# A network of two blocks on one core: five norms summed tile by tile, their output handed on block by block, the result stored in halves

## The chip, the cores and the metric

The kernel is written in Bass (direct instructions and semaphores for each engine) for one Trainium2 chip and runs on one of its cores. The metric is the device time of one execution in microseconds, lower is better. A core has five engines that run their own instruction streams and meet at semaphores: TensorE (PE, matrix products into the accumulation memory PSUM), VectorE (DVE), ScalarE (ACT), GpSimd (POOL) and SyncE (SP). The last two here mostly issue transfers.

## The reference

256 tokens with 1024 features pass through a first block (a chunked delta rule beside causal attention, then a gated feed-forward part) and a second one of two layers, each with a mixer and a lookup of 16 experts of 16384 per head. Between the parts stand norms over the features:

```python
def rmsnorm(x, g):
    xf = x.astype(jnp.float32)
    xf = xf * lax.rsqrt(jnp.mean(xf * xf, axis=-1, keepdims=True) + EPS)
    return (xf * g.astype(jnp.float32)).astype(x.dtype)
...
def _modulate(h, shift, scale):
    return h * (1.0 + scale) + shift
...
        x = x + jnp.einsum("bsd,de->bse", merged, w_out[l])
        h = rmsnorm(x, norm_ffn_g[l])
        u = causal_dwconv(jnp.einsum("bsd,df->bsf", h, w_up[l]), conv_ffn_w[l])
...
        x = x + g1 * y_x
        x = x + g2 * _peer(_modulate(_rmsnorm(x, norm2_g[i]), sh2, sc2),
                           peer_w_q[i], peer_keys[i], peer_u[i], peer_v[i])
```

Everything is float32, and in float32 one matmul of the program shows as two in the trace.

## The kernel before

Features lie on the partitions: `X[:, k, 0:S]` holds feature block k (128 of 1024 features) of the 256 tokens (S), eight blocks in all. The second half of X holds the context tokens. Weights stream from HBM through `ring`, four slots of 128x1024 (512 KB). SP fills a slot when the tile three before it has begun (`slot_begun`), so a product's first tile releases the weights of its fourth.

A dense product is `linear(tiles, kt, rhs, n)` on PE: per output tile, kt matmuls add up in PSUM bank t % 2, then `lin_ready` is raised. VectorE or ScalarE takes the tile out and raises `lin_free`, for which the tile after next waits. Products of at least eight tiles run in a hardware loop of four tiles unless something is to be issued between them (`between`). `parted` is a product whose first two tiles are plain and whose other tiles use input and weights split into a high and a low part: ScalarE writes the high part (`UPI[:, :, 0]`, one copy over all eight blocks), VectorE subtracts for the low part, and both then do the same for each tile's weights. VectorE frees a tile's bank with its last convolution tap.

A norm is done in four steps, each over all eight blocks: ScalarE squares the blocks in one instruction (`squares`), PE multiplies them with a matrix of ones and adds up (`rowsum`, L621, eight matmuls), VectorE scales, adds EPS and takes the reciprocal (`inv_var`, L1825 and L1826, `var`), ScalarE takes the square root (`root`, L1378, `rstd`), and VectorE multiplies (L1832 with a gain, L2260 without). ScalarE must load a table of functions before the root (ACT_TABLE_LOAD). After that the next product begins, when `normed` says that all eight blocks are there. Five such norms are touched:

- place 1: at the program's start, before the first product (`parted(QT_, 0)`)
- place 2: after the output product of the first block (`linear(8, 8, MG, S)`, added to X at L2029), before the up product of the feed-forward part (`parted(FT, ...)`). When it is normed, POOL also loads the parameters of the state space mixer (L411 to L414, 1.0, 1.0, 0.1 and 0.5 MB)
- place 3: after the product of the first mixer (512 columns, added at L2415), before the queries of `peer(0, 0)`, the first expert part
- place 4: after the second product of the second mixer (added at L2531), before the queries of `peer(2, 0)`
- place 5: the final norm, after which SP stores the result (1 MB)

In `peer` the input gets a scale and a shift too: `given` multiplies all blocks by the root's factor (L2260) and then applies scale and shift to each on VectorE (L2262). The norm of the second layer's first part, between places 3 and 4, isn't touched. There, ScalarE already applies scale and shift block by block (L1729) behind VectorE's multiplications (L2438), and the product (L1280) starts with the first block.

## Time and profile before

| | us |
|---|---|
| median of 3 runs | 4147.46 |
| lowest and highest | 4146.97, 4153.78 |
| the profiled execution | 4167.71 |
| its span, first to last instruction | 4165.8 |
| PE busy in the span | 3972.9 (95%) |
| DVE, ACT busy | 2830.0 (68%), 1561.0 (37%) |

Times within one profile are counted from the span's start. A busy share is an average over stages with different limits, so what a wait costs is read where it stands.

### The profile page before, as it was taken

The page shows a single profiled execution, that of the slowest core. Times are in us where ns is not written, and L with a number is a line of the kernel's source. Part 1 is how long each engine was busy: PE and PEld are TensorE (multiplying, and loading weights), DVE is VectorE, ACT ScalarE, POOL GpSimd, SP SyncE. Part 2 cuts the span into 40 slices and gives each one's busy share as a digit, 9 for nine tenths or more (in the row PEclk, how much of TensorE's full clock was granted, in tenths as well). Part 3 has the DMA queues.
Part 4 walks back from the last instruction along what each step waited for, and adds up shares of the span by engine and source line. Part 5 has one row for each costly group of instructions (what it writes and reads, how often), then busy time and mean ns, then how long its engine had stood idle before and what let it go on. Part 6 is the DMA issues. An engine that isn't in the chain of part 4 may idle for free.

```text
span 4165.8 us, 62175 instructions
## 1 busy us (share of the span) xinstructions
PE 3972.9 (95%) x21266; PEld 3270.8 (79%) x21266; DVE 2830.0 (68%) x5136; ACT 1561.0 (37%) x2399; POOL 83.3 (2%) x92
## 2 busy tenths in 40 slices
PE   7899889899899999999999999999978999999998
PEld 7697789454767888888888888888756888888886
DVE  6342366695698777777699777777472797777776
ACT  5201042231138444444218444444321065444443
POOL 0000000000000000000000000000400000000000
PEclk9899999899999999999999999999968999999999
DMA  5213355575453666666652666666663535666664
GB/s 177 73 46 101 106 168 162 163 242 175 148 166 121 188 188 190 188 189 187 201 162 74 195 188 189 189 188 207 161 217 123 185 92 160 189 187 191 187 190 136
DMA packets 209751, 686.41 MB, mean 165 GB/s; under 512 B 36528, under 2 KB 46784, under 8 KB 208464
## 3 DMA queue, kind: packets, MB, share of 16 engines
q1 hardware_dynamic: 173584, 627.88, 48.7%
q0 software_dynamic: 11712, 47.29, 3.7%
q10 hardware_dynamic: 24320, 9.37, 0.9%
q8 instruction: 93, 1.52, 0.2%
q14 instruction: 42, 0.34, 0.0%
HBM read 659.36 MB, written 24.05 MB: 164 GB/s over the span
## 4 chain that ended last, share of the span: by engine, by line
PE 90%; DVE 6%; ACT 2%; DMA 1%; issue 1%; SPq 0%; DVEq 0%; ACTq 0%
PE psum L1011 25%; PE psum L997 16%; PE psum L999 8%; PE psum L1077 7%; PE psum L591 6%; PE psum L637 4%; PE psum L1113 4%; PE psum L661 4%; PE psum L1209 3%; PE psum L884 1%; PE psum L621 1%; DMA ring<-in_w 1%; PE psum L976 1%; PE psum L1269 1%; PE psum L1064 1%; PE psum L1280 1%
## 5 line engine op out<-in xcount | busy, mean ns | idle before, releaser
L1011 PE MATMUL psum<-rows_split_odd,coef_split 128*128 128x512 f32 x2400 | 589.4, 395 | 2.1 <-DVE rows_split_odd L2210 1.1
L2215 DVE TENSOR_REDUCE work<-psum 128x256 f32<-128x512 f32 x356 | 246.3, 692 | 502.1 <-PE psum L999 502.1
L1011 PE MATMUL psum<-rows_split,coef_split 128*128 128x512 f32 x2208 | 532.1, 390 | 0.3 <-issue 0.3
L1011 PEld LDWEIGHTS psum<-rows_split_odd,coef_split 128*128 128x128 f32 x2400 | 436.7, 188 | 104.1 <-issue 4.8
L997 PE MATMUL psum<-input_split,rows_split 128*128 128x512 f32 x1424 | 508.2, 397 | 1.2 <-DVE rows_split L2210 1.2
L997 PE MATMUL psum<-input_split,rows_split_odd 128*128 128x512 f32 x1424 | 504.3, 393 | 0.0
L1538 ACT ACTIVATE work<-work 128x256 f32<-128x256 f32 x356 | 149.0, 419 | 855.2 <-DVE work L2215 855.2
L1011 PEld LDWEIGHTS psum<-rows_split,coef_split 128*128 128x128 f32 x2208 | 402.1, 188 | 81.7 <-issue 0.8
L2210 DVE TENSOR_TENSOR rows_split_odd<-ring,rows_split_odd 128x1024 fp32r<-128x1024 f32 x378 | 460.2, 1218 | 6.0 <-ACT rows_split_odd L1354 6.0
L1354 ACT ACTIVATE rows_split_odd<-ring 128x1024 fp32r<-128x1024 f32 x378 | 398.5, 1055 | 164.2 <-PE psum L1011 161.0
L2210 DVE TENSOR_TENSOR rows_split<-ring,rows_split 128x1024 fp32r<-128x1024 f32 x362 | 440.5, 1217 | 4.5 <-ACT rows_split L1354 4.5
L1354 ACT ACTIVATE rows_split<-ring 128x1024 fp32r<-128x1024 f32 x362 | 381.4, 1054 | 133.7 <-PE psum L1011 129.4
L999 PE MATMUL psum<-input_split,rows_split_odd 128*128 128x256 f32 x1424 | 400.7, 281 | 0.0
L1354 ACT ACTIVATE arena<-psum 128x256 f32 (+6 forms) x265 | 197.6, 750 | 538.8 <-PE psum L1077 348.1
L999 PE MATMUL psum<-input_split,rows_split 128*128 128x256 f32 x1424 | 399.4, 280 | 0.0
L1077 PE MATMUL psum<-arena,ring 128*128 128x256 f32 x1536 | 341.0, 383 | 15.9 <-DVE arena L2262 15.9
L1077 PEld LDWEIGHTS psum<-arena,ring 128*128 128x128 f32 x1536 | 293.6, 192 | 56.6 <-DVE arena L2262 16.7
L997 PEld LDWEIGHTS psum<-input_split,rows_split 128*128 128x128 f32 x1424 | 267.5, 188 | 65.3 <-ACT arena L1354 1.4
L997 PEld LDWEIGHTS psum<-input_split,rows_split_odd 128*128 128x128 f32 x1424 | 267.4, 188 | 61.1
L999 PEld LDWEIGHTS psum<-input_split,rows_split_odd 128*128 128x128 f32 x1424 | 268.5, 189 | 7.9
L999 PEld LDWEIGHTS psum<-input_split,rows_split 128*128 128x128 f32 x1424 | 268.5, 189 | 6.9
L591 PE MATMUL psum<-arena,ring 128*128 128x256 f32 (+1 forms) x992 | 247.2, 412 | 6.4 <-DVE arena L2022 2.4
(408 smaller groups left out, 5101.5 us busy)
## 6 DMA issues: line engine op xcount, KB each, us to landing
ring<-in_w SPq DMA_DIRECT2D x420, 512.0 KB, 3.6
ring<-in_u SPq DMA_DIRECT2D x384, 512.0 KB, 3.6
ring<-in_v SPq DMA_DIRECT2D x384, 512.0 KB, 3.5
scratch_inj<-stage ACTq DMA_DIRECT2D x16, 512.0 KB, 5.6
arena<-scratch_inj POOLq DMA_DIRECT2D x7, 1024.0 KB, 7.6
scratch_cm<-work POOLq DMA_DIRECT2D x8, 512.0 KB, 5.5
scratch_cm<-arena POOLq DMA_DIRECT2D x8, 512.0 KB, 6.3
arena<-scratch_parked POOLq DMA_DIRECT2D x4, 1024.0 KB, 9.2
```

Of the source, the lines that this page charges most:

```text
L591: last = mm(bank(t % 2)[0:m, 0:n], ring[:, (w0 + s // 8) % RING, (s % 8) * P:(s % 8) * P + m], rhs[:, k, 0:n], start=(k == 0), stop=(k == ...
L637: last = mm(bank(t % 2)[:, 0:S], UPR[:, t % 3, w, P * k:P * k + P], UPI[:, k, x, :], start=(k == 0 and w == 0 and x == 0), stop=(k == 7 an ...
L661: ins = mm(bank(t % 2)[:, 0:S], ring[:, (w0 + s // 8) % RING, (s % 8) * P:(s % 8) * P + P], rhs[:, k, 0:S], start=(k == 0), stop=(k == kt ...
L997: mm(bank(b), SPL[b][:, 0, 0, P * k:P * k + P], HR[:, k, :, :], start=(k == 0), stop=False, skip_group_check=True)
L999: last = mm(bank(b)[:, 0:S], SPL[b][:, 0, 1, P * k:P * k + P], HR[:, k, 0, :], start=False, stop=(k == 7), skip_group_check=True)
L1011: last = mm(bank(2 + 2 * i + f), CFR[:, b, c, P * i:P * i + P], parts[:, v, 512 * f:512 * f + 512], start=(first and c == 0 and v == 0), s ...
L1077: last = mm(bank(t % 2)[:, 0:S], ring[:, L.slots % RING, k * P:k * P + P], HT[:, k, :], start=(k == 0), stop=(k == 7))
L1113: last = mm(PS(1024 * b + P * t, P), EB[:, b, t, :], EA[:, b, t, :], start=(t % 4 == 0), stop=True, skip_group_check=True)
L1354: copy = lambda o, i: f(o, i, ACT.Copy)
L1538: f(AC[:, b, :], AC[:, b, :], ACT.Gelu_apprx_tanh).then_inc(sem("gelu_done"), 1)
L2210: tt(parts[:, 1, :], ring[:, w % RING, :], parts[:, 0, :].bitcast(F32), ALU.subtract)\
L2215: dve.tensor_reduce(AC[:, b, :], bank(b).rearrange("p (x t) -> p t x", x=2), AX, ALU.add)\
```

## The change

The five norms are taken apart into blocks. Each square is an instruction of its own. Where a product stands in front (places 2, 3 and 4), `squares_behind` squares a block as soon as its tile has been added to X, and `sum_part` adds it up on PE between the product's tiles, one tile behind. The last two sums follow after the product. VectorE raises `normed` for each block, and the next product waits for block k before its k-th matmul. In `peer` VectorE multiplies block by block and ScalarE applies scale and shift (`inputs_shifted`). The result is stored in two halves. The sum of place 3 moves to bank 6, so the product in front now waits for the last evacuations of that bank after its first tile. Helper lines shift: `sum_part`'s matmul is L628, the plain `rowsum` stays L621.

```diff
-            pool.wait_ge(sem("normed"), 2)
+            pool.wait_ge(sem("normed"), 2 * KD_)
...
-            sp.wait_ge(sem("result_ready"), 1)
-            load(io["out"], out_t, "result_stored")
-            sp.wait_ge(sem("result_stored"), 16)
+            for k in (0, 4):
+                sp.wait_ge(sem("result_ready"), k // 4 + 1)
+                load(io["out"][:, k:k + 4], out_t[:, k:k + 4], "result_stored")
+            sp.wait_ge(sem("result_stored"), 32)
...
+            def sum_part(src, k, b=7, per=1):
+
+                if k % per == 0:
+                    L.take("squares")
+                last = mm(bank(b)[:, 0:S], ones, src[:, k, 0:S], start=(k == 0), stop=(k == 7))
+                if k == 7:
+                    L.mark(last, "rowsum")
+
             pe.wait_ge(sem("inputs_loaded"), 64)
 
-            rowsum(SQX, 8, S)
-            L.take("normed")
+            for k in range(KD_):
+                sum_part(SQX, k)
             def parted(tiles, seen):
 
-                linear(PLAIN, 8, H, S)
+                linear(PLAIN, 8, H, S, part=lambda k: L.take("normed"))
...
-            linear(8, 8, MG, S)
-
-            rowsum(SQX, 8, S)
-            L.take("normed")
+            linear(8, 8, MG, S, between=lambda t: sum_part(SQX, t - 1) if t else None)
+            sum_part(SQX, 7)
             parted(FT, QT_ - PLAIN + 1)
...
+                        if t == 0 and p != 1:
+                            L.take("inputs_shifted")
...
+            def behind(t):
+
+                if t == 0:
+                    last_rows(16)
+                    pe.wait_ge(sem("inj_evacuated"), NPREP)
+                    pe.wait_ge(sem("lags_evacuated"), NPREP)
+                else:
+                    sum_part(SQC, t - 1, b=6)
+
+            linear(8, 8, Z, 512, between=behind, part=lambda k: L.take("gated"))
+            sum_part(SQC, 7, b=6)
             peer(0, 0)
...
-            linear(8, 8, YT, S)
+            linear(8, 8, YT, S, between=lambda t: sum_part(SQC, t - 1) if t else None)
+            sum_part(SQC, 7)
             pe.wait_ge(sem("rows_added"), 5)
             peer(2, 0)
-            rowsum(SQX, 8, S)
+            for k in range(KD_):
+                sum_part(SQX, k, per=4)
...
-            norm(X[:, :, 0:S], SQX, None)
+            for k in range(KD_):
+                L.mark(f(SQX[:, k, :], X[:, k, 0:S], ACT.Square), "squares")
+            root(R1[:, 0:S], R2[:, 0:S])
+
+            def squares_behind(dst):
+
+                for t in range(8):
+                    act.wait_ge(sem("lin_free"), L.lin + t + 1)
+                    L.mark(f(dst[:, t, :], X[:, t, 0:S], ACT.Square), "squares")
+                L.lin += 8
...
                 if p != 1:
-                    L.mark(f(SQX2[:, :, 0:S], X[:, :, 0:S], ACT.Square), "squares")
+                    root(R1[:, 0:S], R2[:, 0:S])
+                    for k in range(KD_):
+                        L.take("inputs_scaled")
+                        L.mark(f(HT[:, k, :], HT[:, k, :], ACT.Identity, scale=SA[:, 0 if p == 0 else 1, 1, k, 0:1],
+                                 bias=MOD[:, 0 if p == 0 else 1, 24 + k, 0:1]), "inputs_shifted")
                     if p == 0:
                         L.mark(f(SQC, X[:, :, S:2 * S], ACT.Square), "squares")
-                    root(R1[:, 0:S], R2[:, 0:S])
...
+            for d in (0, 4):
+                L.take("acc_evacuated")
+                L.mark(f(SQX[:, d:d + 4, :], XT[:, d:d + 4, :], ACT.Square), "squares")
+            root(R1[:, 0:S], R2[:, 0:S])
...
+            def norm_input(name):
+
+                inv_var(1.0 / D, bank(7)[:, 0:S], R1[:, 0:S])
+                for k in range(KD_):
+                    L.mark(stt(H[:, k, 0:S], X[:, k, 0:S], col(name, k), R2[:, 0:S], ALU.mult, ALU.mult), "normed")
...
-                    inv_var(1.0 / D, bank(7)[:, 0:S], R1[:, 0:S])
-                    L.give(given(HT, 0, R2[:, 0:S]), "normed")
+                    inv_var(1.0 / D, bank(6 if p == 0 else 7)[:, 0:S], R1[:, 0:S])
+                    for k in range(KD_):
+                        L.mark(tt(HT[:, k, :], X[:, k, 0:S], R2[:, 0:S], ALU.mult), "inputs_scaled")
+                    dve.wait_ge(sem("inputs_shifted"), (24 if p == 0 else 48))
```

How the order on the engines moves is shown at two places. On PE at place 2, before (L591 is a matmul of a product, L621 a sum, the branches are the loop):

```order
L591 MATMUL psum<-arena,ring 128x256 x32
L606 UNCONDITIONAL_BRANCH
L591 MATMUL psum<-arena,ring 128x256 x32
L606 REGISTER_ALU
L606 COMPARE_AND_BRANCH
L621 MATMUL psum<-arena,small 128x256 x8
L591 MATMUL psum<-H,ring 128x256 x16
```

And now, after the first product's loop (L628 is `sum_part`; the pair of one sum and eight matmuls comes five times between the first row and the last sums, of which two stand here):

```order
L591 MATMUL psum<-arena,ring 128x256 x16
L628 MATMUL psum<-arena,small 128x256
L591 MATMUL psum<-arena,ring 128x256 x8
L628 MATMUL psum<-arena,small 128x256
L591 MATMUL psum<-arena,ring 128x256 x8
L628 MATMUL psum<-arena,small 128x256 x2
L591 MATMUL psum<-H,ring 128x256 x16
```

Six of the eight sums now stand between tiles of the product, the loop is written out, and two sums remain behind it.

On ACT at place 2, with what each row waits for, before (the Square over all blocks, the table load, the root, the copy of UPI):

```order
L1373 ACTIVATE arena<-X 128x2048 [waits lin_free,probs_evacuated]
L1378 ACT_TABLE_LOAD [waits var]
L1378 ACTIVATE work<-work 128x256 [waits squares]
L1354 ACTIVATE up_input<-H 128x8x256 [waits normed,rstd]
L1354 ACTIVATE up_rows<-ring 128x1024 [waits slot_loaded0]
```

And now:

```order
L1406 ACTIVATE arena<-X 128x256 [waits lin_free,probs_evacuated]
L1406 ACTIVATE arena<-X 128x256 [waits lin_free] x7
L1394 ACT_TABLE_LOAD
L1394 ACTIVATE work<-work 128x256 [waits var]
L1370 ACTIVATE up_input<-H 128x8x256 [waits normed,rstd]
L1370 ACTIVATE up_rows<-ring 128x1024 [waits slot_loaded0]
```

The Square is eight rows, each behind its own tile, and the table load no longer carries the wait for the variance, which has moved to the root.

## Rows read from the trace of the kernel before

**Rows 1.** The page: the chain that ended last, by engine, shares of the span

```profile
PE 90%; DVE 6%; ACT 2%; DMA 1%; issue 1%; SPq 0%; DVEq 0%; ACTq 0%
```

**Rows 2.** Timeline, PE: the product at place 2, and sums behind a matmul

```profile
502.48 27.89 PE L591 MATMUL psum<-arena,ring 128*128 128x256 f32 x128 [1.34 <-DVE arena L2026]
...
1073.97 3.62 PE L621 MATMUL psum<-arena,small 128*128 128x256 f32 x16
```

**Rows 3.** Timeline, place 2: start us, us, instruction [idle before <-releaser]

```profile
531.05 1.91 ACT L1373 ACTIVATE arena<-X 128x2048 f32<-128x2048 f32 x1 [71.03 <-DVE X L2029]
...
538.53 0.43 DVE L1825 TENSOR_SCALAR work<-psum 128x256 f32<-128x256 f32 x1 [7.57 <-PE psum L621]
...
540.82 1.28 ACT L1378 ACT_TABLE_LOAD   x1 [7.86 <-DVE work L1826]
542.12 0.42 ACT L1378 ACTIVATE work<-work 128x256 f32<-128x256 f32 x1
542.64 3.26 DVE L1832 SCALAR_TENSOR_TENSOR H<-X,small,work 128x256 f32<-128x256 f32 x8 [1.90 <-ACT work L1378]
545.96 9.53 PE L591 MATMUL psum<-H,ring 128*128 128x256 f32 x32 [7.54 <-DVE H L1832]
...
559.99 12.29 PE L637 MATMUL psum<-up_input,up_rows 128*128 128x256 f32 x99 [1.65 <-DVE arena L1861]
```

**Rows 4.** Windows at place 2: us, busy per engine, PEclk, DMA share, GB/s

```profile
533.00:538.50 5.50, 5.41 (x16) 4.14 (x16) 0.00 (x0) 0.00 (x0) 0.00 (x0) 0.69 0.00 0
...
540.00:541.00 1.00, 0.00 (x0) 0.00 (x0) 0.74 (x1) 0.18 (x1) 0.00 (x0) 0.76 0.00 0
...
550.00:557.00 7.00, 7.00 (x39) 6.31 (x38) 2.40 (x4) 0.77 (x2) 0.00 (x0) 0.95 1.01 411
```

**Rows 5.** The chain that ended last, behind place 2: start us, us, what

```profile
547.36 9.33 DMA ring<-in_w
```

**Rows 6.** Timeline, place 1

```profile
19.07 6.67 PE L621 MATMUL psum<-arena,small 128*128 128x256 f32 x16 [19.07 <-ACT arena L1373]
...
33.19 9.90 PE L591 MATMUL psum<-H,ring 128*128 128x256 f32 x32 [7.45 <-DVE H L1832]
...
37.45 1.22 DVE L1853 TENSOR_TENSOR up_rows<-ring,up_rows 128x1024 fp32r<-128x1024 f32 x1
...
40.19 1.52 DVE L1861 SCALAR_TENSOR_TENSOR arena<-psum,small,arena 128x255 f32<-128x255 f32 x3 [1.51 <-ACT arena L1406]
...
42.74 2.50 PE L637 MATMUL psum<-up_input,up_rows 128*128 128x256 f32 x18
```

**Rows 7.** Timeline, places 3 and 4: the Squares, the sums taken up, a product

```profile
1051.24 1.91 ACT L1581 ACTIVATE arena<-X 128x2048 f32<-128x2048 f32 x1 [56.14 <-DVE X L2415]
...
1060.11 0.42 DVE L1825 TENSOR_SCALAR work<-psum 128x256 f32<-128x256 f32 x1 [9.25 <-PE psum L621]
...
3208.34 1.91 ACT L1581 ACTIVATE arena<-X 128x2048 f32<-128x2048 f32 x1 [29.49 <-DVE X L2531]
...
3217.24 0.42 DVE L1825 TENSOR_SCALAR work<-psum 128x256 f32<-128x256 f32 x1 [8.99 <-PE psum L621]
...
3225.06 20.06 PE L1077 MATMUL psum<-arena,ring 128*128 128x256 f32 x80 [7.93 <-DVE arena L2262]
```

**Rows 8.** Timeline, the untouched norm between places 3 and 4

```profile
2953.05 0.42 DVE L1825 TENSOR_SCALAR work<-psum 128x256 f32<-128x256 f32 x1 [1.11 <-PE psum L621]
...
2956.34 4.04 ACT L1729 ACTIVATE H<-H,tail 128x256 f32<-128x256 f32 x8 [0.62 <-DVE H L2438]
2957.08 18.08 PE L1280 MATMUL psum<-H,ring 128*128 128x256 f32 x81 [0.69 <-ACT H L1729]
```

**Rows 9.** Timeline, place 5: the last blocks, the sums, the store

```profile
4143.59 3.23 DVE L2338 SCALAR_TENSOR_TENSOR arena<-psum,tail,arena 128x256 f32<-128x256 f32 x8 [1.33 <-PE psum L1042]
...
4148.96 5.09 PE L621 MATMUL psum<-arena,small 128*128 128x256 f32 x16 [4.62 <-ACT arena L1373]
...
4161.55 0.34 SPq L489 DMA_DIRECT2D out_x<-arena  x1
```

More of the change, by code:

```diff
@@ L280, in build @@
         SQF = A(0, 8, S)
-        SQX2 = A(0, 8, 2 * S)
         Z = A(0, 16, 512)
@@ L1049, in peer @@
                     pe.wait_ge(sem("x_back"), 16)
-                else:
-                    rowsum(SQX2, 8, S)
-                    L.take("normed")
                 l0 = L.lin
@@ L1217, in _ @@
             L.slots += 48
-            linear(8, 8, Z, 512, between=lambda t: None if t else last_rows(16), part=lambda k: L.take("gated"))
-            pe.wait_ge(sem("inj_evacuated"), NPREP)
-            pe.wait_ge(sem("lags_evacuated"), NPREP)
+            def behind(t):
[7 more added lines that the diff above has]
+            sum_part(SQC, 7, b=6)
             peer(0, 0)
@@ L1390, in input_high @@
             def input_high(norms):
-                act.wait_ge(sem("normed"), norms)
+                act.wait_ge(sem("normed"), norms * KD_)
                 copy(UPI[:, :, 0, :], H[:, :, 0:S]).then_inc(sem("parts_high"), 1)
@@ L1479, in _ @@
                 L.give(copy(PT[:, h, :], PS(1024, 4, 512)[:, :, 0:384]), "probs_evacuated")
-            others(24)
-            act.wait_ge(sem("lin_free"), L.lin)
-            norm(X[:, :, 0:S], SQX, None)
+            others(16)
+            squares_behind(SQX)
+            root(R1[:, 0:S], R2[:, 0:S])
             input_high(2)
@@ L1716, in _ @@
             L.lin += 16
-            others(8)
-            act.wait_ge(sem("lin_free"), L.lin)
+            squares_behind(SQC)
             peer(0, 0)
@@ L1795, in _ @@
             evacuate(8, lambda t, ps: f(SG[:, t, :], ps[:, 0:S], ACT.Sigmoid))
-            others(8)
-            act.wait_ge(sem("lin_free"), L.lin)
+            squares_behind(SQC)
             peer(2, 0)
-            L.take("acc_evacuated")
-            L.take("acc_evacuated")
-            norm(XT, SQX, None)
+            for d in (0, 4):
+                L.take("acc_evacuated")
+                L.mark(f(SQX[:, d:d + 4, :], XT[:, d:d + 4, :], ACT.Square), "squares")
+            root(R1[:, 0:S], R2[:, 0:S])
         @block.vector
@@ L1841, in _ @@
             cp(CSP[:, :, 0:2], CS).then_inc(sem("modulation_operands"), 1)
-            L.give(norm(X[:, :, 0:S], col("norm_mix", 0, 8), H[:, :, 0:S], 8, 1.0 / D), "normed")
+            def norm_input(name):
+                inv_var(1.0 / D, bank(7)[:, 0:S], R1[:, 0:S])
+                for k in range(KD_):
+                    L.mark(stt(H[:, k, 0:S], X[:, k, 0:S], col(name, k), R2[:, 0:S], ALU.mult, ALU.mult), "normed")
+            norm_input("norm_mix")
             def input_low(seen):
@@ L2030, in _ @@
             evacuate(8, add_x, 0)
-            L.give(norm(X[:, :, 0:S], col("norm_ffn", 0, 8), H[:, :, 0:S], 8, 1.0 / D), "normed")
+            norm_input("norm_ffn")
             seen = QT_ - PLAIN + 1
@@ L2438, in _ @@
                     L.mark(tt(H[:, k, r], x[:, k, :], R2[:, r], ALU.mult), "inputs_scaled")
-            dve.wait_ge(sem("inputs_scaled"), 3 * KD_)
+            dve.wait_ge(sem("inputs_scaled"), 4 * KD_)
             L.do(dve.memset(CSP, 0.0))
@@ L2534, in _ @@
             peer(2, 1, 0, 0)
-            L.give(norm(XT, col("final", 0, 8), out_t, 8, 1.0 / D), "result_ready")
+            inv_var(1.0 / D, bank(7)[:, 0:S], R1[:, 0:S])
+            for k in range(KD_):
+                ins = stt(out_t[:, k, :], XT[:, k, :], col("final", k), R2[:, 0:S], ALU.mult, ALU.mult)
+                if k % 4 == 3:
+                    L.mark(ins, "result_ready")
 _row, FIRST_ROW = SEGS["q0"][0], []
```

## The prediction

> **What bounds the kernel now.** I read four views. First the page's chain that ended last, to see whose time an edit must shorten: TensorE holds 90% of it, VectorE 6%, ScalarE 2% [rows 1]. So work taken off TensorE's chain counts, and so does each stretch in which TensorE stands still for the other two. Then the timeline around each of the five norms that the diff touches, which shows such stretches. At place 2 TensorE ends the product at 530.37 us (502.48 + 27.89) [rows 2], waits for one Square over all eight tiles (531.05), adds them up, and waits again until 545.96 while the sum is turned into a factor and all eight blocks are multiplied [rows 3]. From 530.37 to 545.96 nothing but the sums runs on it: 5.41 of 15.6 us. Third, the windows: while it sums, the granted clock is 0.69 of full, so it fell from 2.4 to 1.2 GHz after TensorE had stood idle, rose while it summed and fell again in the next wait, at about 540.5 (0.76 from 540 to 541) [rows 4]. So even the sums ran slowly: eight take 6.67 us at place 1 [rows 6] against 3.62 us where TensorE had worked right before [rows 2]. Fourth, the chain of waits behind place 2 holds a weight load of 9.33 us [rows 5].
>
> **A sum inside a product.** The product runs 64 matmuls in 27.89 us with no gap, 0.436 us each [rows 2]. A sum is a matmul of the same size, so seven cost 3.05 us, and the eighth alone 3.62 − 3.05 = 0.57 us from start to result. Sums 0 to 5 stand between tiles and push the end of the product back by 6 × 0.436 = 2.6 us; sum 6 runs while the last tile is evacuated and squared. It doesn't wait for its square: at place 2 the Square could start 0.68 us after a tile's end (531.05 − 530.37), and one of 256 columns takes 0.42 us, as the square root of the same size does [rows 3]; a tile lasts 3.49 us. ScalarE stood idle for 71.03 us before that Square, so the seven early squares cost nothing; without that cover they would add 7 × 0.42 us.
>
> After the last tile there remain one Square (0.42), one sum (0.57) and two handovers of 0.1 (as from the root, 542.12 + 0.42, to the first multiplication at 542.64 [rows 3]): 1.2 us. So VectorE takes the sum up at the old start of the big Square + 2.6 + 1.2:
> - place 2: 531.05 + 3.8 = 534.85, before 538.53 [rows 3]: 3.7 us earlier
> - place 3: 1051.24 + 3.8 = 1055.05, before 1060.11 [rows 7]: 5.05
> - place 4: 3208.34 + 3.8 = 3212.15, before 3217.24 [rows 7]: 5.1
>
> At place 1 no product stands in front. TensorE starts on the first square instead of the eighth, after 0.42 instead of 1.91 us, and goes on at its 0.83 us a sum [rows 6]: 1.5 us.
>
> **The table load.** At places 1, 2 and 5 ScalarE's load of the square root's table began only when the variance was there (540.82, and 1.28 us later the root) [rows 3]. In the order of before this load carries that wait; in the changed one it carries none, because squares are only counted now and not waited for. Places 3 and 4 already had it so. It then runs under the sums: 1.28 us each at places 1, 2 and 5. The Trainium skill ("ScalarE: Activation LUTs", What ACT_TABLE_LOAD costs) puts a switch of tables at 1.28 us of load plus 1.38 us of drain. By that, as an estimate, three places would give 8.0 us instead of 3.8 and the time would be 4104. The trace shows the root at 542.12, 0.02 us after the load's end [rows 3]. No drain stands between them, so the sum takes 1.28 and the rule gets no chance of its own.
>
> **Normed input block by block.** At places 1 and 2 eight multiplications take 3.26 us [rows 3]; the next product now starts behind the first, 7 × 0.4 = 2.8 us earlier. At places 3 and 4 VectorE did one multiplication over all tiles and eight scale-and-shifts; now it does eight multiplications and ScalarE scales and shifts behind it. The trace has this very pipeline in another norm: the sum is taken up at 2953.05 and the product starts at 2957.08, 4.03 us [rows 8], against 7.82 us at place 4 (3217.24 to 3225.06) [rows 7]: 3.8 us, and as much at place 3, where the code is the same. TensorE stays idle for about 4 us in front of these products, so I let the first tiles run at 1.2 GHz as before. At place 3 the Square of the context half (1.9 us) moves behind ScalarE's eight blocks, which take 4.04 us [rows 8] from 0.6 us after the root; it ends 6.5 us after the root. The first tile, 1.4 us and eight matmuls at 0.83 us, ends later, so the Square is hidden.
>
> What might eat the 2.8 us is the work behind it: the split input (UPI) still waits for all eight blocks. Take the eighth block's end (33.1 at place 1) as zero. The third tile waited for TensorE and began at 9.6 (42.74) [rows 6]. Now TensorE reaches it at 6.8. It also needs the bank of the first tile: VectorE is done with the splits at 5.5 (37.45 + 1.22) and then has the first tile's three taps before it, 1.52 us [rows 6], which makes about 7.1. So 2.5 us survive at this tile, and as TensorE had to wait once more for taps behind it, I leave the term at 2.8, with 1.5 as the lower bound if ScalarE's order of work holds it up.
>
> **The weight load at place 2.** Tile 0's first matmul releases the load of the fourth tile's weights. Before, that load was issued at 547.36, behind POOL's SSM loads (2.6 MB, released by the last normed block), at a DMA share of 1.01 and 411 GB/s [rows 4], and it took 9.33 us [rows 5]; TensorE idled 1.65 us before the fourth tile at 559.99 [rows 3]. Now it is issued 2.8 us sooner, about 1.7 us ahead of POOL's first load, and ought to land within some 4 us. The fifth tile's weights then share with POOL, but are wanted only about 10 us after the last block, when 3.2 MB at 411 GB/s have landed. I take 1.6 us; bounds 0 and 1.65.
>
> **Place 5.** The squares go in two halves as VectorE finishes them. The first four can be summed from about 4146.5, the rest from 4148.2, ready at 4150.15 if the clock is still high, against 4154.05 (4148.96 + 5.09) [rows 9]: 3.9 us. At 1.2 GHz throughout (6.67 us) it would be 0.9. TensorE begins after some 2.2 us of idling instead of 4.62 [rows 9], so I take 3.9. Table load: 1.28. The store of 1 MB took 4.25 us from its issue at 4161.55 [rows 9] to the end of the span; the second half is 0.5 MB of which the first is gone: about 1 us, bounds 0 and 1.5.
>
> **Sum.** Place 1: 1.5 + 1.3 + 2.8 = 5.6. Place 2: 3.7 + 1.3 + 2.8 + 1.6 = 9.4. Place 3: 5.05 + 3.8 = 8.85. Place 4: 5.1 + 3.8 = 8.9. Place 5: 3.9 + 1.3 + 1 = 6.2. Together 38.9 us, so 4167.7 − 38.9 = 4128.8 for the profiled execution. That one lies 20 us above the median of the runs shown; from the median it makes 4108.6. Nothing behind the places runs to a clock of its own: the weights stream on release by TensorE, so the rest should move forward whole.
>
> **The rivals.**
> - Short: the waits come back in part. The fifth tile's load at place 2 is late instead of the fourth's, the sums at place 5 run at 1.2 GHz, place 1 keeps 1.5 of 2.8: about 1.6 + 3 + 1.3 + 2 us lost (the last for places 3 and 4, if ScalarE's pipeline starts later than the row's): 31 us, 4117. For it: DMA stood at its ceiling there.
> - Long: gaps of 3.5 to 4 us no longer bring the clock down, and the next products start at 2.4 GHz. That saves up to 2.7 us per place on the first tile, most of it capped by VectorE and ScalarE: 45 us, 4102. Against it: at place 2 the clock fell at 540.5, only 2.1 us after the sums' end [rows 4].
> - Slower: TensorE, made to wait for squares between tiles, drops to 1.2 GHz inside the three products. They last 27.9 us at places 2 and 4 and, by the same pace for twice the columns, 49 us at place 3 (56 × 0.87): about 105 us. At half speed they would take 105 us more, less the 39 won: 4214. It decides from 39 us of product at the low clock. Against it: a square is ready 1.2 us after its tile, and TensorE looks for it 3.5 us after.
> - No change: the next stages are bound by weights, and what is won waits there. At places 1, 3 and 4 the ring is full when the product starts. 4147.
>
> **Chances.** Forecast 0.64, short 0.16, long 0.14, no change 0.03, slower 0.03. The forecast's own range is 4104 to 4114; with short and long, and the runs' own scatter of a few us, 4099 to 4121. A measurement of this kernel can tell about 0.2%, 8 us: faster 0.94, same 0.03, slower 0.03.
>
> **What would show it.** In the profile after: single sums of about 0.43 us between tiles, at a clock of 1.00; about 1.2 us from the last Square's start to the variance's first step; table loads that end before the reciprocal does; the product's first matmul right behind the first normed block; the up product's fourth tile not waiting for DMA; two stores at the end. I'd be wrong if TensorE's idle time between tiles of these products grew, if the fifth tile waited as long as the fourth had, or if the clock in the products fell.

## The result, and the profile after

| | kernel before | changed kernel |
|---|---|---|
| median of this comparison, us | 4148.51 (4 executions, 4146.97 to 4153.78) | 4126.46 (4 executions, 4116.85 to 4129.57) |
| profiled execution, its span, us | 4167.71, 4165.8 | 4129.57, 4127.8 |
| mean granted clock of the profiled execution | 0.970 | 0.976 |

The ratio is 0.9941, with an interval from 0.9922 to 0.9959: faster, by 22 us between the medians. I had predicted 4109 (4099 to 4121). The sign was right; the time lies 5 us above the range and 17.5 above the value. Yet the profiled executions lie 38.1 us apart, and the sum had said 38.9. Both facts have to be explained.

The chain that ended last, by engine, answers to [rows 1]: TensorE holds one per cent more, and there is as little else in it.

```profile
PE 91%; DVE 6%; DMA 1%; ACT 1%; issue 1%; SPq 0%; DVEq 0%; ACTq 0%
```

Where the 38 us went can be read by laying the instructions of VectorE and TensorE of the two traces side by side, and noting how much sooner each starts:

| from, before (us) | to, before (us) | sooner at its end, us | gained in it | the sum said |
|---|---|---|---|---|
| start | 42.74, third tile at place 1 | 6.4 | 6.4 | 5.6 |
| 502.48, product at place 2 | 680.13, end of the up product | 11.6 | 5.2 | 9.4 |
| 1001.47 | 1077.69, behind place 3 | 23.5 | 9.5 | 8.85 |
| 3178.91 | 3247.01, behind place 4 | 33.6 | 9.4 | 8.9 |
| 4137.94, last expert | end | 38.0 | 4.3 | 6.2 |
| all other stretches | | | 3.2 | 0 |

The five places give 34.8. The last row is no work of the change: it is steps of 1 to 2.5 us of either sign, in stages where the granted clock of the two executions differs (0.76 from 763 to 815 us before, 0.84 in the same stage of the changed kernel).

**Place 2**, the timeline of the changed kernel, answers to [rows 3]:

```profile
526.37 0.59 PE L628 MATMUL psum<-arena,small 128*128 128x256 f32 x2
...
527.15 0.42 ACT L1406 ACTIVATE arena<-X 128x256 f32<-128x256 f32 x1 [3.47 <-DVE X L2064]
527.58 1.28 ACT L1394 ACT_TABLE_LOAD   x1
...
527.62 0.70 PE L628 MATMUL psum<-arena,small 128*128 128x256 f32 x2 [0.65 <-ACT arena L1406]
528.42 0.42 DVE L1852 TENSOR_SCALAR work<-psum 128x256 f32<-128x256 f32 x1 [1.31 <-PE psum L628]
...
531.20 3.26 DVE L1874 SCALAR_TENSOR_TENSOR H<-X,small,work 128x256 f32<-128x256 f32 x8 [0.56 <-ACT work L1394]
531.79 9.77 PE L591 MATMUL psum<-H,ring 128*128 128x256 f32 x32 [3.47 <-issue]
...
546.61 1.06 ACT L1370 ACTIVATE up_rows<-ring 128x1024 fp32r<-128x1024 f32 x1 [2.81 <-DMA ring<-in_w]
...
549.89 6.32 PE L645 MATMUL psum<-up_input,up_rows 128*128 128x256 f32 x38 [2.59 <-DVE arena L1896]
```

Up to the product everything came as worked out. From the last Square to the variance it takes 1.27 us, the table load lies under the sum and the first steps of the variance, and the product starts 0.59 us behind the start of the first normed block. From the start of the product in front (now 496.05) VectorE takes up the sum at 32.37 us, before 36.05: 3.68, predicted 3.7. Then the bottom two rows: ScalarE waits 2.81 us for weights and TensorE 2.59 for what VectorE makes of them. It is the fifth tile; the fourth no longer waits. The prediction had named this as a sign of being wrong, a fifth tile that waits as long as the fourth had: 2.59 us for 1.65. The chain that ended last shows that load, where before it held the fourth tile's of 9.33 us [rows 5]:

```profile
538.71 7.88 DMA ring<-in_w
```

The windows (us, busy time of PE, PEld, DVE, ACT and POOL, granted clock, DMA share, GB/s) show the clock as in [rows 4], lower after the gap in front of the product:

```profile
524.00:528.00 4.00, 3.35 (x16) 2.57 (x14) 0.42 (x1) 0.84 (x2) 0.00 (x0) 1.00 0.44 131
528.00:532.00 4.00, 0.53 (x3) 0.24 (x2) 2.98 (x5) 1.28 (x2) 0.00 (x0) 0.79 0.00 0
532.00:536.00 4.00, 4.00 (x10) 3.16 (x11) 2.45 (x7) 1.45 (x1) 1.24 (x3) 0.50 0.42 126
```

**Place 4** answers to [rows 7]; place 3 reads the same:

```profile
3187.08 0.70 PE L628 MATMUL psum<-arena,small 128*128 128x256 f32 x2 [1.52 <-ACT arena L1406]
3187.89 0.42 DVE L1852 TENSOR_SCALAR work<-psum 128x256 f32<-128x256 f32 x1 [1.31 <-PE psum L628]
...
3191.18 4.04 ACT L1609 ACTIVATE arena<-arena,tail 128x256 f32<-128x256 f32 x8 [0.62 <-DVE arena L2304]
...
3191.92 12.44 PE L1082 MATMUL psum<-arena,ring 128*128 128x256 f32 x47 [4.14 <-ACT arena L1609]
```

From the variance to the product it is 4.03 us, the very figure of [rows 8].

**Place 5** answers to [rows 9]; the last line is from the windows:

```profile
4109.89 3.23 DVE L2375 SCALAR_TENSOR_TENSOR arena<-psum,tail,arena 128x256 f32<-128x256 f32 x8 [1.33 <-PE psum L1048]
4111.58 1.06 ACT L1827 ACTIVATE arena<-arena 128x1024 f32<-128x1024 f32 x1 [3.22 <-DVE arena L2375]
...
4113.22 5.38 PE L628 MATMUL psum<-arena,small 128*128 128x256 f32 x16 [2.57 <-DVE arena L2375]
...
4118.71 0.43 DVE L1852 TENSOR_SCALAR work<-psum 128x256 f32<-128x256 f32 x1 [5.59 <-PE psum L628]
```

```profile
4114.00:4116.00 2.00, 2.00 (x7) 1.62 (x6) 0.00 (x0) 1.49 (x2) 0.00 (x0) 0.57 0.00 0
```

The first half's Square is done at 4112.64, but TensorE starts at 4113.22, and its releaser is VectorE: at the end of `peer` it still waits for all eight additions. Then it sums at 0.57 of full clock, which is not so in every execution (see the second profile below). So much for the traces; why the medians lie 22 us apart and not 38 they don't tell.

### The profile page after: what moved, and what is told of

Read it like the earlier page. It is cut to its first block, busy times and chain, and to the rows that moved or that the text cites. A ratio compares the mean times of both kernels' runs of the same rounds, so it can differ in the third digit from the quotient of the medians.

```text
span 4127.8 us, 62206 instructions
## 1 busy us (share of the span) xinstructions
PE 3958.7 (96%) x21266; PEld 3263.7 (79%) x21266; DVE 2825.2 (68%) x5134; ACT 1573.8 (38%) x2444; POOL 83.3 (2%) x92
## 4 chain that ended last, share of the span: by engine, by line
PE 91%; DVE 6%; DMA 1%; ACT 1%; issue 1%; SPq 0%; DVEq 0%; ACTq 0%
PE psum L1017 26%; PE psum L1003 16%; PE psum L1005 8%; PE psum L1082 7%; PE psum L591 6%; PE psum L1118 4%; PE psum L645 4%; PE psum L669 4%; PE psum L1214 3%; PE psum L890 1%; PE psum L982 1%; PE psum L1283 1%; PE psum L1067 1%; DMA ring<-in_w 1%; PE psum L1294 1%
## 5 line engine op out<-in xcount | busy, mean ns | idle before, releaser
L591 PE MATMUL psum<-arena,ring 128*128 128x256 f32 (+1 forms) x992 | 249.8, 411 | 7.4 <-DVE arena L2057 2.4
```

Of the source, the lines that this page charges most:

```text
L591: last = mm(bank(t % 2)[0:m, 0:n], ring[:, (w0 + s // 8) % RING, (s % 8) * P:(s % 8) * P + m], rhs[:, k, 0:n], start=(k == 0), stop=(k == ...
```

## The experiments

**Both kernels again, without an edit.**

> The kernel before, unchanged, so that a second profile of it stands beside its times. Ratio 1.000 within 0.003. Theory A (the five places are worth the 38 us that the two profiles show, and the first profiled execution of before held some 20 us of loss outside them): the new profile shows the five stretches as long as before (15.6 us from the product's end to the next product at place 2, 18.0 at place 3, 18.3 at place 4) and is about 15 to 20 us shorter somewhere else. Theory B (in ordinary executions the clock costs less at the five places, so that they are worth only some 22 us): the new profile is shorter by 15 to 20 us at the five places themselves.

> The changed kernel, unchanged, in five rounds. Ratio 0.9925 to 0.996 by what was measured so far. Theory A: its profile agrees with the first one at the five places within 1 us each, and whatever makes its runs differ by 13 us lies outside them. Theory B: the same, but the runs differ at the five places.

The kernel before gave 4156.30 (12 executions, 4147.61 to 4166.97) beside 4159.99 (18 executions, 4145.17 to 4167.94): ratio 0.9993, interval 0.9979 to 1.0008. The changed kernel gave 4123.89 (6 executions, 4116.90 to 4132.51), ratio 0.9921, interval 0.9902 to 0.9940: 32 to 36 us faster. The times of the kernel before fall into two groups. Of its 47 executions ahead of e9, all told, 26 lie from 4143.73 to 4154.30 (mean 4150.9) and 21 from 4159.48 to 4168.66 (mean 4164.0), with none between. My base, the median of three, was from the lower group; the execution whose profile I had read, 4167.71, is from the upper one. Both groups are nearly equal in number, so as far as the record shows it was chance that all four executions of the first comparison fell into the lower one.

The new profile of the kernel before fell into the upper group too (4162.97), so it could not show where the groups part. The one of the changed kernel agrees with the first to within 1 us at places 1 to 4, but not at place 5:

```profile
4105.84 3.23 DVE L2375 SCALAR_TENSOR_TENSOR arena<-psum,tail,arena 128x256 f32<-128x256 f32 x8 [1.33 <-PE psum L1048]
...
4109.17 3.69 PE L628 MATMUL psum<-arena,small 128*128 128x256 f32 x16 [2.57 <-DVE arena L2375]
...
4112.97 0.42 DVE L1852 TENSOR_SCALAR work<-psum 128x256 f32<-128x256 f32 x1 [3.90 <-PE psum L628]
```

```profile
4110.00:4112.00 2.00, 2.00 (x11) 1.77 (x10) 0.00 (x0) 1.44 (x2) 0.00 (x0) 1.00 0.00 0
```

Behind the same stop of 2.57 us the eight sums run at a clock of 1.00 and take 3.69 us instead of 5.38. Place 5 is 1.7 us shorter for it, with nothing changed in the program.

**Places 3 and 4 alone.** The changed kernel with the edits of places 1, 2 and 5 taken back; in the queries' norms all stays:

```diff
-            for k in range(KD_):
-                sum_part(SQX, k)
+            rowsum(SQX, 8, S)
+            L.take("normed")
...
-            linear(8, 8, MG, S, between=lambda t: sum_part(SQX, t - 1) if t else None)
-            sum_part(SQX, 7)
+            linear(8, 8, MG, S)
+            rowsum(SQX, 8, S)
+            L.take("normed")
...
-                sum_part(SQX, k, per=4)
+            rowsum(SQX, 8, S)
```

> Only places 3 and 4 changed (sums in the two products, input of the queries block by block), places 1, 2 and 5 as before. Theory A: the two stretches shrink by 9.5 and 9.4 us as in the profile after, so the time falls by 17 to 19 us, ratio 0.9955. Theory B: about half of that, 8 to 11 us, ratio 0.9977.

4138.55 (7 executions), ratio 0.9957, interval 0.9941 to 0.9972: about 18 us by the ratio. The times alone don't decide between the theories, since the base is of two groups: from the lower group of the same comparison (8 executions, mean 4151.6) it is 13 us. The trace does. Beside the first profile of the kernel before, places 3 and 4 are 9.9 and 9.6 us shorter in it, beside the third one (e8) 7.5 and 9.6.

**GpSimd's loads later and earlier.** The fifth tile's weights were late at place 2. In e4 GpSimd's loads wait until eight more tiles have begun; in e5 three of the four go out during the squares and the last after the sums.

```diff
# e4
-            pool.wait_ge(sem("normed"), 2 * KD_)
+            pool.wait_ge(sem("conv_begun"), QT_ + 8)
# e5
-            pool.wait_ge(sem("normed"), 2 * KD_)
+            pool.wait_ge(sem("squares"), KD_ + 4)
             pool.dma_start(RAW, io["ssm_b"]).then_inc(sem("ssm_loaded"), 16)
-            pool.dma_start(RAWC, io["ssm_c"]).then_inc(sem("ssm_loaded"), 16)
...
+            pool.wait_ge(sem("rowsum"), 5)
+            pool.dma_start(RAWC, io["ssm_c"]).then_inc(sem("ssm_loaded"), 16)
```

> The changed kernel with POOL's four SSM loads at place 2 held back until the ninth tile of the up product is tapped, so that they no longer run beside the fourth and fifth tile's weights. If the fifth tile waits only for DMA (2.59 us of idling before it in the profile after), the stretch from the up product's first matmul to its fifth tile falls from 18.1 to about 15.5 us, and the time is 2 to 3 us under the changed kernel's, ratio to before 0.990 to 0.9935. Rival: another tile's load waits later, when the held-back loads run, and the time stays that of the changed kernel.

> The changed kernel with GpSimd's four loads for the state-space stage issued earlier than in it: three once four of the eight squares of the norm before the FFN up product are taken, the fourth once their sums are done. Theory A (the gain missing at that norm is the wait of the fifth tile for its weights, because GpSimd's loads run beside them): the idle 2.59 us ahead of the fifth tile falls under 0.5 us and the chain no longer shows the load of ring<-in_w of 7.88 us there; from the last sum of the norm to the end of the fifth tile the stretch is 2 to 3 us shorter, nothing is given back behind it (within 0.5 us up to 600 us of the span). Rival B (the weights are late for another cause, the ring being freed late while TensorE stands still): the wait stays within 0.5 us of 2.6. Rival C (the loads now take the room of the weights of the product in front): tiles of the product in front of the norm wait by 1 us or more, and the stretch up to the fifth tile is no shorter.

Chain that ended last, from the fifth tile on, first e4 and then e5:

```profile
563.82 7.58 DMA ring<-in_w
```

```profile
546.52 63.58 PE psum L646 x530
```

In e4 the wait only moved: GpSimd issues at 561.46, and TensorE stands still for 2.54 us before 574.70, behind a load of 7.58 us. From 500 us to the end of the up product e4 gains 1.4 us on the changed kernel (VectorE's rows, side by side). In e5 the whole product is one piece of TensorE's chain with no load in it. Its first up-tile behind this norm starts 4.96 us later than in the changed kernel (the stages up to 185 us lost that), its last row 0.61 later: 4.4 us gained here, so place 2 comes to 5.2 + 4.4 = 9.6 where the sum said 9.4. Without GpSimd's loads beside the fifth tile's the term holds; that they are only a part of the cause, e7 will show. The time of e5 is one execution, 4127.62, and no measure of 4 us. e4's is 4126.36 (5 executions), ratio 0.9917.

**The last norm block by block.**

```diff
                     if p == 1:
                         rowsum(SQI, KD_, S)
-                    L.take("acc_evacuated")
-                    L.take("acc_evacuated")
+                        L.take("acc_evacuated")
+                        L.take("acc_evacuated")
...
-                    if p and d == 3:
+                    if p == 1 and d == 3 or p == 2 and d < 7:
                         L.mark(ins, "acc_evacuated")
...
-                sum_part(SQX, k, per=4)
+                sum_part(SQX, k)
...
-            for d in (0, 4):
+            for d in range(8):
                 L.take("acc_evacuated")
-                L.mark(f(SQX[:, d:d + 4, :], XT[:, d:d + 4, :], ACT.Square), "squares")
+                L.mark(f(SQX[:, d, :], XT[:, d, :], ACT.Square), "squares")
```

> The changed kernel, in which the last norm is also done block by block: VectorE marks each of its eight additions, ScalarE squares each block, TensorE sums each block and no longer waits for the end of all additions first. Theory A (the last norm gained 4.3 us and not 6.2 because the sums began only behind all eight blocks and then ran at 1.2 GHz): the sums run inside VectorE's 3.23 us of additions, the last one ends 0.8 to 1.4 us after the last addition, where in the changed kernel it ends 5.5 us after it; the last stretch is 4 to 4.7 us shorter and the time 4120 us by the medians (ratio about 0.991). Rival B (the clock falls here whatever is done, and eight sums at 1.2 GHz are slower than VectorE's additions): the last sum ends 2.5 to 3 us after the last addition, and the stretch is 2.5 to 3 us shorter.

Its timeline at place 5:

```profile
4109.66 3.23 DVE L2375 SCALAR_TENSOR_TENSOR arena<-psum,tail,arena 128x256 f32<-128x256 f32 x8 [1.33 <-PE psum L1048]
4110.18 3.16 ACT L1827 ACTIVATE arena<-arena 128x256 f32<-128x256 f32 x8 [2.05 <-DVE arena L2375]
...
4110.65 3.72 PE L628 MATMUL psum<-arena,small 128*128 128x256 f32 x16 [0.23 <-ACT arena L1827]
...
4114.48 0.42 DVE L1852 TENSOR_SCALAR work<-psum 128x256 f32<-128x256 f32 x1 [1.59 <-PE psum L628]
```

Additions, squares and sums now run beside each other, and the variance comes 4.82 us after the first addition where the changed kernel needs 8.82: 4.0 us. The clock stays at 1.00 there. Beside the second profile, whose sums ran at 1.00 too, 2.3 us are left (4.82 for 7.13). The median is 4124.77 (4 executions), ratio 0.9924, which is too coarse for 4 us; the stretch shows it.

**The clock kept up behind the sums.** The edit at place 4; places 1 to 3 have the same with 5, 6 and 8 products:

```diff
+            def beat(n):
+                for k in range(n):
+                    mm(bank(5)[:, 0:S], ones, small[:, 0:S], start=(k == 0), stop=(k == n - 1))
...
             sum_part(SQC, 7)
+            beat(8)
             pe.wait_ge(sem("rows_added"), 5)
             peer(2, 0)
```

> The changed kernel with additional products of constants behind the sums of the first four norms (5, 6, 8 and 8 of them, into a bank that nothing reads), so that TensorE stands still for a shorter time before the next product. The outputs are unchanged. Theory A (behind the norms before the queries the first tile runs at 1.2 GHz, and this costs time): the granted clock there is 1.00 where the changed kernel shows 0.50 for 6 us, the first tile ends 1.5 to 2.1 us sooner at each of the two places (the last block is shifted at 3195.2, the tile ends at 3195.7 for 3197.7), nothing at the norm before the FFN (its fifth tile waits for weights) nor at the first norm (its clock was 1.00): 3 to 4 us in all, time about 4121. Rival B (ScalarE's shifts set the end and TensorE follows at either clock): under 0.5 us at each place. Rival C (the clock is lost later in place of here): the first tile gains, and the same 2 us is missing within the next 30 us.

Place 4 in its timeline, and a window there:

```profile
3180.78 3.62 PE L635 MATMUL psum<-small 128*128 128x256 f32 x16
...
3184.33 4.04 ACT L1618 ACTIVATE arena<-arena,tail 128x256 f32<-128x256 f32 x8 [0.62 <-DVE arena L2313]
...
3185.08 10.09 PE L1089 MATMUL psum<-arena,ring 128*128 128x256 f32 x44 [0.68 <-ACT arena L1618]
...
3189.16 0.38 ACT L1379 ACTIVATE arena<-psum 128x256 f32<-128x256 f32 x1 [0.79 <-PE psum L1089]
```

```profile
3183.00:3186.00 3.00, 2.32 (x11) 1.51 (x10) 2.45 (x8) 2.08 (x5) 0.00 (x0) 1.00 0.00 0
```

TensorE's gap shrinks from 4.14 to 0.68 us and the clock stays at 1.00. The first tile is evacuated 4.83 us after ScalarE's first block (3189.16 − 3184.33); in the changed kernel, where the clock is 0.50 there, 6.53 us (3197.71 − 3191.18): 1.7 us. At place 3 the next sums wait for the Square of the context half instead, and only 0.4 us is won. At place 2 I had expected nothing, and there were 2.5 us from the root to the fifth tile (530.29 to 547.01, for 530.67 to 549.89). The chain shows why:

```profile
535.70 8.01 DMA ring<-in_w
...
547.01 63.02 PE psum L651 x523
```

GpSimd's loads are where they were, and the fifth tile's load takes 8.01 us, no less than the 7.88 of the changed kernel. But it is issued at 535.70 instead of 538.71. The second tile releases it, and the second tile begins sooner when the first runs at full clock. By the end of the up product 4.0 us are gained, so place 2 comes to 9.2 us without moving a load. The fifth tile was late for two reasons, a long transfer and a late start, and taking away either is nearly enough.

The median is 4123.01 (6 executions, 4118.52 to 4125.62).

**A third profile of the kernel before,** without an edit:

> The kernel before, unchanged, for one more profile. Theory A (its executions differ by 20 us because TensorE stands at 1.2 GHz for different lengths in its stages full of gaps; my base of 4147 us was the low end of that): an execution of under 4155 us has a mean granted clock of 0.975 or more, and against the two profiles of 4163 and 4168 us (0.973, 0.970) its gain lies in steps of 1 to 4 us in the stages at 100 to 500, 760 to 820 and 2940 to 3160 us, none in the stages of the experts. Rival B (the difference lies in transfers): it lies in waits for the DMA rings, at the same granted clock.

Its time, 4154.22, is of the lower group, and its trace shows where the groups part. The windows and two rows of TensorE in the injection stage, first of the kernel before as profiled at first (4167.71):

```profile
3038.00:3041.00 3.00, 2.30 (x24) 2.02 (x23) 2.66 (x5) 2.80 (x3) 2.54 (x3) 1.00 0.18 33
3041.00:3044.00 3.00, 3.00 (x23) 3.00 (x22) 2.17 (x6) 0.45 (x1) 0.09 (x1) 0.75 1.04 356
3044.00:3047.00 3.00, 3.00 (x19) 2.76 (x18) 1.37 (x2) 1.44 (x1) 0.00 (x0) 0.50 0.99 348
```

```profile
3040.38 5.15 PE L1269 MATMUL psum<-arena 128*128 128x64 f32 x32 [0.70 <-DVE arena L2488]
...
3046.50 13.91 PE L1269 MATMUL psum<-arena 128*128 128x64 f32 x64
```

The same in the third profile:

```profile
3035.50:3038.50 3.00, 2.30 (x23) 2.02 (x23) 2.61 (x5) 2.74 (x3) 2.48 (x3) 1.00 0.31 38
3038.50:3041.50 3.00, 3.00 (x29) 3.00 (x28) 2.22 (x6) 0.50 (x2) 0.15 (x1) 1.00 0.97 328
3041.50:3044.50 3.00, 3.00 (x30) 2.87 (x30) 2.64 (x5) 2.36 (x2) 0.00 (x0) 1.00 1.01 347
```

```profile
3042.26 7.36 PE L1269 MATMUL psum<-arena 128*128 128x64 f32 x64
```

The instructions are the same, the stop of 0.70 us in front of them too. Behind it one execution falls to 1.2 GHz and runs 64 products in 13.91 us, the other stays at 2.4 GHz and takes 7.36. With three more batches to go the first loses 11.6 us in this stage alone. Theory A had the clock right and the place wrong: not many stages of a microsecond or two each, but one stage with two courses. Another 2.4 us are at place 3, where the eight sums took 5.09 us in this profile and 6.67 in the first. The second profile (e1, 4162.97) has the long course too.

**The stop filled.** In both kernels three products of constants stand in that stop; e11 is the changed kernel with them and with the edits of e5, e6 and e7, the last without place 1.

```diff
             turn_tokens(7)
             turn_groups(6)
+            for k in range(3):
+                mm(bank(7)[:, 0:S], ones, small[:, 0:S], start=(k == 0), stop=(k == 2))
             inject(4)
```

> The kernel before, with three additional products of constants (into a bank that nothing reads) in TensorE's stop of 0.70 us ahead of the injection of the fifth batch (3039.7 of its span); outputs unchanged. Two profiles of the kernel before fall to 1.2 GHz about 2 us behind that stop and stay there for 30.7 us, the third stays at 2.4 GHz through the same instructions and is 11.6 us shorter in that stage. Theory A (the two groups of times of the kernel before, 26 executions of 4143.7 to 4154.3 and 21 of 4159.5 to 4168.7, are these two courses, and the stop decides which it takes): the granted clock is 1.00 from 3040 to 3055, no execution lies above 4157, median 4151. Rival B (the low use of TensorE in the injections decides, not the stop): both groups remain in about equal parts. Rival C (the groups come from somewhere else): both groups remain although the clock is kept at that place.

> The changed kernel with the same three products at the same place in the program (about 3016 us of its span). All five profiles of it and of its close variants show the 30.7 us at 1.2 GHz there (e7: 37.5 us), and its times have 14 us less only now and then. Theory A (the change itself gains its 35 to 39 us, but the base of 4147 was the course at 2.4 GHz, while the changed kernel nearly always takes the one at 1.2 GHz): 1.00 there, and 12 to 14 us less than the changed kernel: median 4112 (4108 to 4118), about 38 us less than the kernel before with the same filler. Rival B: the clock falls there all the same, median 4124 to 4126.

> The changed kernel with what the runs have pointed to: GpSimd's loads earlier (e5), the last norm block by block (e6), additional products behind the sums of the second, third and fourth norm (e7), and the three products ahead of the fifth injection. Sum by the stretches read so far: 3 us (e5 and e7 at the norm before the FFN), 0.5 and 1.7 us (e7 at the norms before the queries), 4.2 us (e6), 13 us (filler): 22 us less than the changed kernel's 4126, median 4104 (4098 to 4110), ratio to the kernel before about 0.988. Rival: without the filler's effect 4117; and if one of the stages at 110 to 480 us falls otherwise, 2 to 5 us either way.

Windows of the stage: the changed kernel, then e9, then e10.

```profile
3017.00:3032.00 15.00, 15.00 (x80) 14.77 (x81) 7.40 (x16) 4.76 (x5) 0.67 (x1) 0.55 0.61 206
```

```profile
3038.00:3053.00 15.00, 15.00 (x133) 14.73 (x131) 11.90 (x23) 7.73 (x7) 3.17 (x5) 1.00 0.69 215
```

```profile
3015.00:3030.00 15.00, 15.00 (x133) 14.64 (x132) 12.18 (x23) 8.07 (x7) 3.17 (x5) 1.00 0.65 211
```

Filled, both kernels keep the short course: 133 products in 15 us instead of 80. All 11 executions of e9 lie between 4143.93 and 4155.35, median 4150.26; beside them 6 of 15 of the unfilled kernel lay above 4160. e10 gives 4118.55 (5 executions, 4116.15 to 4121.98), less than the changed kernel's 4126.46 by 7.9 us, not by the 12 to 14 I expected, though the two profiles differ by 11.5 us in this stage. Its executions no longer reach 4123 and more, which 7 of 10 of the changed kernel did; the other three (4116.85, 4116.90, 4121.10) lie where e10 lies, and may have had the short course without a filler. None of them was traced. e11 gives 4106.41 (4 executions, 4105.56 to 4110.06), ratio 0.9896, interval 0.9880 to 0.9912: 44 us faster than the kernel before and the fastest version of all, 2 us from its sum of 4104. That nearness is luck in part: the filler gave 7.9 us where the sum had 13, the other edits 12.1 (4118.55 − 4106.41) where it had 9.4.

## Why the prediction was wrong

**The step that failed** is the one behind the sum: "That one lies 20 us above the median of the runs shown; from the median it makes 4108.6". I took the 20 us for scatter that a change passes through whole, and moved the gain over to the median. But 11.6 of them were one stage in its long course, which the trace in front of me held: 30 us at half clock from about 3042 on. The three timed executions weren't traced; by their times they are of the group with the short course there. The profiled one is not, and nothing says that a changed kernel keeps the base's course. All six profiles of the changed kernel and of the variants that keep its five places and leave this stage alone (e2, e4, e5, e6, e7) have the long one. Counted from the profiled execution, as the sum was made, 4128.8 stands beside 4129.57, but that is luck in part: the five places gave 34.8 us for 38.9, and 3.2 came from stages that the change doesn't touch.

The 17.9 us between 4126.46 and 4108.6 split by the filled kernels, where the course is the same for both:
- 2.8: three executions were a low sample even of the short course (4147.46, and 4150.26 in e9; the lower group's mean is 4150.9).
- 7.2: the sum was too large. With the stop filled in both the change is worth 4150.26 − 4118.55 = 31.7 us, ratio 0.9924, for 38.9.
- 7.9: the long course in the changed kernel (4126.46 − 4118.55).

These are differences of medians of two comparisons; with all ten unfilled executions of the changed kernel (median 4125.0) the last is 6.5.

**A clock that differs from execution to execution** is also in the sum itself. I had given each place one price, read from one execution. Three pairs of profiles, each the kernel before beside the changed one, with the same course in the injection stage (us, rounded one by one):

| place | the sum said | first profiles | e1, e2 | e9, e10 |
|---|---|---|---|---|
| 1 | 5.6 | 6.4 | 5.4 | 4.6 |
| 2 | 9.4 | 5.2 | 6.0 | 5.2 |
| 3 | 8.85 | 9.5 | 9.7 | 6.1 |
| 4 | 8.9 | 9.4 | 8.4 | 7.3 |
| 5 | 6.2 | 4.3 | 6.0 | 5.7 |
| together | 38.9 | 34.8 | 35.5 | 29.0 |

The eight sums of the kernel before explain much of it. At place 3 they took 6.67, 6.63 and 3.69 us in the three profiles, at place 4 6.74, 6.67 and 5.33, at place 1 6.67, 6.00 and 5.18. Place 3 in the first profile and in e9:

```profile
1053.30 6.67 PE L621 MATMUL psum<-arena,small 128*128 128x256 f32 x16 [3.35 <-ACT arena L1581]
```

```profile
1054.51 3.69 PE L621 MATMUL psum<-arena,small 128*128 128x256 f32 x16 [3.35 <-ACT arena L1583]
```

Both stand behind a stop of 3.35 us. What they lose by the clock is what hiding them can win.

**Of the sum's terms** the sums inside the product (3.68 for 3.7), the hidden table load and the blockwise input (4.03 us from variance to product at place 4, as in the row I took it from) held, and with them the two norms before the queries where the clock was as in the first profile (9.5 and 9.4 for 8.85 and 8.9, and e3). Mis-sized were:
- Place 2, 9.4: it measured 5.2. "The fifth tile's weights then share with POOL, but are wanted only about 10 us after the last block": ScalarE wanted them at 543.8, 9.3 us after the last block's end, and they came at 546.6. My rival "short" named this wait. I had counted the bytes that share the queues, but not when the fifth tile's load is issued: at 538.71, behind a first tile at 0.50 of full clock. Without GpSimd's loads (e5) the place gives 9.6, with the clock kept and the loads in place (e7) 9.2.
- Place 5, 6.2: it measured 4.3 in the first profiles and 6.0 in e1 and e2. I had the sums end 6.56 us behind the first addition's start (4150.15 − 4143.59). In the changed kernel VectorE takes them up 8.82 us behind it, in e2 7.13. The 1.7 us between the two are the clock, which I had put at full. The 0.6 that are left in e2 are a wait: I let the sums of the first half start when that half was squared, but the order of the changed kernel shows TensorE's wait for both halves in front of them. I had not read it. e6, without that wait, takes 4.82.
- Place 3, 8.85: 9.5 between the first two profiles, 6.1 between e9 and e10. In e9 the eight sums of the kernel before run at a clock of 1.00, in 3.69 us instead of 6.67, so there was 3 us less to win. I had sized the place from one execution with the clock down, and place 4 as well.
- Place 1, 5.6: it measured 6.4, 5.4 and 4.6, as the sums of the kernel before differ.

**The rivals.** "Short" came true in two of its four parts, the fifth tile and the clock at place 5, the latter in the first profile and e10 but not in e2. Its 31 us are near the 31.7 of the filled kernels, but not by the parts that it names alone. "Long" did not come true: the clock still fell in the gaps (0.50 at places 2 and 4), and e7 shows what it would have brought, 4.0 us at place 2, 1.7 at place 4, 0.4 at place 3. "Slower" did not: between tiles TensorE never waited for a square. "No change" did not.

**Left open:** why the changed kernel takes the long course so often. Every part of the program in front of the stage can shift it; e3, with places 3 and 4 alone, had the short one in its profile. Its unfilled times show no gap between groups, so how often it takes the short one can't be counted from them. The stop alone doesn't decide it, since the third profile of the kernel before has the same 0.70 us and the short course. And the filler both ends the stop and moves what follows by up to 0.9 us; which of the two counts was not separated.

## What to carry to other kernels

Before a sum made on a profile is moved to another execution's time, find the stage in which the two differ: take a second and third profile of the same kernel, lay the instructions side by side, and look for a stretch at half clock that one has and the other hasn't. Where a term is time at half clock, give it two prices. When a wait for weights is removed, ask which queue's transfers now meet the next tile's, and when that load is issued; moving the intruder in front of the gap kept the gain, moving it behind only moved the wait, and an earlier issue kept most of it too. And in the order of the changed kernel read every wait in front of an instruction that is meant to start earlier, not only the new one.

## What the runs showed of the hardware

A stretch of identical instructions can run at either clock level from one execution to the next, and keep it: from the fifth injection on, 128x64 products fell to 1.2 GHz behind a stop of 0.70 us in two of three profiles of the kernel before and stayed there until the stage ended, at 13.91 us for 64 products against 7.36. In this stage that makes 11.6 us of an execution of 4150. The Trainium skill ("TensorE: Matmul & The Clock Gate", A second HAM failure mode: psum-queue depth-cycling) tells of a kernel whose clock swings because of short idles between groups of products. The runs fit this, as the clock is 0.58 of full from 3040 to 3055 us in the first profile and 1.00 in e9 with the stop filled; that a short stop is enough by itself they don't show, since the third profile stayed at 1.00 behind it. Filling the stop with idle work of TensorE cost at most little: e9 is 0.9991 of the kernel before, interval 0.9977 to 1.0005. Beside the nine executions of the lower group in the same comparison (mean 4148.6) its mean is 4150.4, so a cost of 2 us isn't excluded.
